# Unread products of the identity on TensorE in the waits of the head, of routing and of the opening of the experts

## The chip, the cores and the metric

The kernel runs on one core of a Trainium2 chip. The metric is the device time of one execution in microseconds. One execution is also profiled; its trace is what is read here.

## What is computed

Two layers of a transformer on 256 tokens of width 2048, in float32. Layer 0 mixes with an mLSTM and a gated linear attention, layer 1 with sparse attention. After each mixer stands a layer norm and a mixture of 16 experts, of which each token takes two, chosen by a router:

```python
for layer in range(DEPTH):
    mix = ab_mixer(h, ...) if layer % 2 == 0 else dsa_mixer(h, positions, ...)
    h = layer_norm(DEEPNORM_ALPHA * h + mix, ...)
    ffn = moe_ffn(h, router_w, router_bias, w_gate, w_up, w_down)
    h = layer_norm(DEEPNORM_ALPHA * h + ffn, ...)
```

## The kernel before

Every engine has a program written out by hand, and the engines wait for one another by semaphores. SyncE (SP) issues the loads, ScalarE (ACT) and VectorE (DVE) split float32 operands into a high and a low part and do the arithmetic between products, GpSimd (POOL) makes constants, TensorE (PE) multiplies. TensorE works through its list in order, so an instruction that waits holds back all that stand behind it.

**Head.** TensorE waits for the identity matrix `ident` (GpSimd, L729), then turns the first two pairs of token blocks as they arrive (`token_pair`, transposes at L794), and then runs `unit(0, 0)`. A *unit* is 12 products of 128x512 (L813, L814, L815) with 256 rows of a weight matrix; it waits for the low part of its weights, which VectorE makes at L1927 out of what ScalarE leaves at L1449. Units are the work of the whole mixer.

**Routing.** `route(lay)` stands at the end of each mixer. It turns the last quarter of the residual rows in two groups of four transposes (L794), the second when VectorE has added the residual (L2190); multiplies it by the router's weights (`route_part`, L878) when ScalarE has copied the turned rows; sums the logits (L1072); and waits for `mask_ready`, that is for VectorE's selection of experts. Then five small products count each expert's slots (L1080 to L1085), from which VectorE works out the slots (L2311), the number of rounds (L2332), the selection matrices `pick` (L2317) and the shares.

**Opening of the experts.** The first pair of experts has nothing gathered yet: TensorE takes its tokens as rows (`tokens_as_rows`, L1109 and L1110), turns the selection (L1155) and the shares (L1157), waits until ScalarE has copied the rows out of PSUM (L1657), turns them back (`turn_rows`, L1117), waits for the copy of that (L1662) and begins the first *step*. A step (`project`, L1137) is 8 products with one slot of expert weights, 12 steps make a pair, 8 pairs a layer. When a step's last product is done, `step_used` lets SyncE load the next step's weights into the slot that comes free; so loads run only as fast as steps release slots. ScalarE's list has two parts of the normalised rows (`h_hi`, L1639) ahead of the copy at L1657, and these wait for VectorE (L2235).

PSUM has eight banks `ps0` to `ps7`; `bank_of` gives each tile of the mixers its bank, and the expert steps use banks 0 to 5 by number.

Of the kernel before, what the change touches and what calls it, by code (L numbers as in the profile page):

```python
# [14 lines left out]
P = 128  # L15
# [84 lines left out]
def tile_banks():  # L100


    banks, pair, turn, apart = [], 0, 0, False
    for stage, count, _ in tile_plan():
        apart = apart or stage == "chunk1_3"
        for i in range(count):
            if not apart:
                banks.append(len(banks) % 8)
            elif stage.startswith("chunk1_") or stage.startswith("out1_"):
                banks.append(2 * pair + i)  # L110
            else:
                banks.append(4 + turn)
                turn = (turn + 1) % 4
        if apart and (stage.startswith("chunk1_") or stage.startswith("out1_")):
            pair = 1 - pair
    return banks


def program(nc, a, out):
    first, drained_by, n = {}, "", 0  # L120
    bank_of = tile_banks()
# [7 lines left out]
    with ctx:  # L129
        def sbuf(name, shape, dt=FP32):  # L130
            return ctx.enter_context(nc.sbuf_tensor(name, shape, dt))
# [40 lines left out]
        ident = sbuf("ident", [P, P])  # L172
# [43 lines left out]
        w_small0, _ = carve(arena, QK_AT, [KT, P])  # L216
        nat, _ = carve(arena, TT * 2 * NH * (DV + 1), [2, TT, BANK])
# [29 lines left out]
        cmf, _ = carve(arena2, o + P, [P])  # L247
# [25 lines left out]
        xc_hi, _ = carve(arena, 0, [KT // 2, BANK])  # L273
        xp_hi, _ = carve(arena, 0, [2, KT, P])
# [3 lines left out]
        last_rows, _ = carve(arena, o - FF, [2, BANK])  # L278
# [46 lines left out]
        QIN, _ = carve(arena, X1_AT + KT * SEQ, [TT, IH + 2, IDH])  # L325
        attn_T, o = carve(arena, ATTN_AT, [AH, SEQ])
        qiT, _ = carve(arena2, 0, [IH // 2 + 1, SEQ])
# [3 lines left out]
        x_full, _ = carve(arena2, o2, [4, 2, SEQ])  # L331
# [22 lines left out]
        ps = [ctx.enter_context(nc.psum_tensor(f"ps{i}", [P, BANK], FP32)) for i in range(8)]  # L354
# [105 lines left out]
        def all_drained(eng, stage):  # L460

            for who in "AD":
                eng.wait_ge(drained[who], drained_by[:first[stage]].count(who))
# [15 lines left out]
        def chunk_stage(lay, c):  # L479


            n_in = len(chunks[lay])
            return f"chunk{lay}_{c}" if c < n_in else f"out{lay}_{c - n_in}"
# [302 lines left out]
        def _(pe):  # L786
            def transposes(stage, i, sources, identity=None):
# [6 lines left out]
                    last = nc.tensor.transpose(t[0:m, n * P:n * P + k], src, ident[0:k, 0:k])  # L794
                last.then_inc(psum_full, 1)

            def unit(lay, n, hi, lo):


                c, e = place(lay, n)  # L800
                stage = chunk_stage(lay, c)
                opens = e == 0
                pe.wait_ge(w_lo_ready, (UNITS[0] if lay == 1 else 0) + n + 1)
                w_l = raw_unit(lay, n)[1].rearrange("p (k n) -> p k n", k=2)
                w_h = high_unit(n).rearrange("p (k n) -> p k n", k=2)
                for tt in range(TT):
                    if opens:
                        drained_before(pe, stage, tt)
                    t = tile(stage, tt)[:, :]
                    for k in range(2):  # L810
                        x_h = hi(2 * e + k, tt)
                        x_l = lo[:, 2 * e + k, tt * P:(tt + 1) * P]
                        nc.tensor.matmul(t, x_h, w_l[:, k, :], start=(opens and k == 0), stop=False)  # L813
                        nc.tensor.matmul(t, x_h, w_h[:, k, :], start=False, stop=False)  # L814
                        last = nc.tensor.matmul(t, x_l, w_h[:, k, :], start=False, stop=(ends_tiles(lay, n) and k == 1))  # L815
                    if ends_tiles(lay, n):
                        last.then_inc(psum_full, 1)
                if not ends_tiles(lay, n):
                    last.then_inc(unit_used, 1)
# [40 lines left out]
            def raw_transposes(lay, c):  # L860


                for tt in range(TT):
                    t = first[f"out{lay}_{c}"] + tt
                    pe.wait_ge(drained["D"], drained_by[:t + 1].count("D"))
                    transposes(f"raw{lay}_{c}", tt, [h[:, tt, (4 * c + k) * P:(4 * c + k + 1) * P] for k in range(4)])

            def route_part(lay, c):


                stage = f"part{lay}_{c}"
                pe.wait_ge(router_scaled, lay + 1)
                t = first[stage] - 1
                for who in "AD":
                    pe.wait_ge(drained[who], drained_by[:t + 1].count(who))
                drained_before(pe, stage, 0)
                for k in range(4):
                    last = nc.tensor.matmul(tile(stage)[32 * k:32 * k + 32, 0:SEQ], scaled_w[:, 4 * c + k, :], rawT[:, k, :],  # L878
                                            start=True, stop=True, skip_group_check=True)
                last.then_inc(psum_full, 1)  # L880
# [46 lines left out]
            def token_pair(half):  # L927


                pe.wait_ge(x_loaded[half], 16)  # L930
                transposes("xT0", half, [mix[:, tt, k * P:(k + 1) * P] for k in (2 * half, 2 * half + 1) for tt in range(TT)])
# [8 lines left out]
            def wait_token_tiles(n):  # L940
                pe.wait_ge(drained["D"], drained_by[:first["xT0"] + n].count("D"))

            pe.wait_ge(ident_ready, 1)
            token_pair(0)
            token_pair(1)
            wait_token_tiles(1)
            unit(0, 0, token_hi, x_lo0)
            token_quad(1)
# [15 lines left out]
            for i in range(2):  # L964
                drained_before(pe, "decay", i)
                for j in range(2):
# [18 lines left out]
                             start=True, stop=True).then_inc(psum_full, 1)  # L985
# [36 lines left out]
            for tt in range(TT):  # L1022
                pe.wait_ge(state_ready, 6 if tt else 3)
                for hp in range(2):
                    i = 2 * tt + hp
                    drained_before(pe, "gO", i)
                    for j in range(2):
# [3 lines left out]
                                         skip_group_check=True)  # L1031
                        for c in ([1] if tt == 0 else [2, 3]):
# [3 lines left out]
                                                    start=False, stop=True, skip_group_check=True)  # L1036
# [25 lines left out]
                out_units(c, 0, 8)  # L1062

            def route(lay):
                raw_transposes(lay, 3)
                route_part(lay, 3)
                stage = f"logit{lay}"
                drained_before(pe, stage, 0)
                t = first[stage] - 1
                pe.wait_ge(drained["D"], drained_by[:t + 1].count("D"))  # L1070
                for tt in range(TT):
                    last = nc.tensor.matmul(tile(stage)[:, tt * NE:(tt + 1) * NE], rparts[:, tt * P:(tt + 1) * P], quarters[:, :],  # L1072
                                            start=True, stop=True)
                last.then_inc(psum_full, 1)

                pe.wait_ge(mask_ready, lay + 1)
                for i in range(2):
                    drained_before(pe, f"pos{lay}", i)
                t = tile(f"pos{lay}", 0)
                nc.tensor.matmul(t[:, 0:NE], before[:, :], chosen[:, 0, :], start=True, stop=True)  # L1080
                nc.tensor.matmul(t[:, NE:2 * NE], ones[:, :], chosen[:, 0, :], start=True, stop=False)
                nc.tensor.matmul(t[:, NE:2 * NE], before[:, :], chosen[:, 1, :], start=False, stop=True).then_inc(psum_full, 1)
                t = tile(f"pos{lay}", 1)
                nc.tensor.matmul(t[:, 0:NE], ones[:, :], chosen[:, 0, :], start=True, stop=False)
                nc.tensor.matmul(t[:, 0:NE], ones[:, :], chosen[:, 1, :], start=False, stop=True).then_inc(psum_full, 1)  # L1085

            def experts(lay):
# [25 lines left out]
                def turn_rows(i, c):  # L1113
                    b = c % 2
                    pe.wait_ge(s["drained"][b], turned_at(i, 2 * (c // 2) + 1))
                    for kk in range(4):
                        last = nc.tensor.transpose(ps[6 + b][:, kk * P:(kk + 1) * P], pair_quad(i, c)[:, kk, :], ident[:, :])  # L1117
                    last.then_inc(s["full"][b], 1)
# [22 lines left out]
                def pair(g, i, first):  # L1141
# [14 lines left out]
                    for tt in range(TT):  # L1156
                        last = nc.tensor.matmul(ps[0][:, SEQ:SEQ + 2], pick8[:, tt, mine].bitcast(FP32), comb_g[:, tt, 2 * i:2 * i + 2],  # L1157
                                                start=(tt == 0), stop=(tt == TT - 1), skip_group_check=True)
                    last.then_inc(s["pT_full"], 1)
                    if opens:  # L1160
                        turn_rows(0, 0)
                    elif i == 0:
                        for k in range(8):
                            gather_tile(g, k)
# [42 lines left out]
                    for st in range(8, STEPS):  # L1207
# [7 lines left out]
                        for jj in range(w.shape[2]):  # L1215
                            j = rows + jj
                            for c in range(w.shape[3] // BANK):
                                for e in range(2):
                                    last = nc.tensor.matmul(ps[2 + 2 * half + c][e * CAP:(e + 1) * CAP, :], hT_e[:, j, e * CAP:(e + 1) * CAP],  # L1219
                                                            w[:, e, jj, c * BANK:(c + 1) * BANK], start=(j == 0), stop=(j == 3),  # L1220
                                                            skip_group_check=True)
# [14 lines left out]
                        pair(g, i, first)  # L1236

                route(lay)
                all_drained(pe, f"xT{lay + 1}" if lay == 0 else f"pos{lay}")
                group(0, True)  # L1240
                pe.wait_ge(routed, lay + 1)
# [4 lines left out]
                for tt in range(TT):  # L1246
                    for c in (2, 3):
                        pe.wait_ge(s["y_ready"], 4 * x + c + 1)
                        if c == 2:
                            pe.wait_ge(s["drained"][tt], n_r * 48 + 4 + 2)  # L1250
                        nc.tensor.matmul(last_bank(tt, c)[:, :], pick_T[:, 1, tt * P:(tt + 1) * P].bitcast(FP32), last_rows[:, c - 2, :],
                                         start=True, stop=True).then_inc(s["full"][tt], 1)
# [1500 lines left out]
```

## Time and profile before

| what | value |
|---|---|
| median of three runs | 1735.87 us (1734.84 to 1739.33) |
| the profiled execution | 1737.88 us |
| its span, first to last instruction | 1736.1 us |
| TensorE busy | 1607.9 us, 93% of the span |
| VectorE, ScalarE busy | 729.0 us, 472.8 us |
| mean granted clock of TensorE | 0.983 |
| read from HBM | 534.82 MB, 309 GB/s over the span |

The busy time of TensorE is pipelined time: a record of 0.39 us may stand at a pitch of 0.23 us from the next, so pitches are read from starts. In the rows below a row of the timeline gives start, duration, engine, line, operation, result and operands, shape and the count of records merged in it; a bracket gives the idle time of that engine before the row and what ended it. A transpose is one record; a product of float32 operands, such as those of L1017, L1080 and L1137, is two records. The granted clock is 1.00 at 2.4 GHz and 0.50 at 1.2 GHz.

### The profile page before, as it was taken

The numbers are of one execution on the slowest core, as the hardware profiler recorded it, in microseconds if no ns is written. First come the engines' busy times: TensorE is split into PE (matmuls) and PEld (weight loads), VectorE is DVE, ScalarE is ACT, GpSimd is POOL, SyncE is SP. The second block draws the span as 40 slices with busy tenths as digits, with TensorE's granted clock in tenths as the row PEclk, the third lists the DMA queues.
The fourth block names the chain that finished last, engine by engine and source line by source line (L and its number), as shares of the span: only waits on it lengthen the run. The fifth ranks groups of instructions, "written<-read, shape, count | busy, mean of one in ns | idle before, by whom it ended". The sixth has DMA issues, their size and how long they took to land.

```text
span 1736.1 us, 18518 instructions
## 1 busy us (share of the span) xinstructions
PE 1607.9 (93%) x7351; PEld 942.0 (54%) x7351; DVE 729.0 (42%) x1233; ACT 472.8 (27%) x711; POOL 19.3 (1%) x38
## 2 busy tenths in 40 slices
PE   8999999997999989988879999999799999998885
PEld 7888887885343335322238788877534333532221
DVE  6675565656122112111147797656712221111015
ACT  5565445433110101000034335554311110100000
POOL 1000000000000000000000000000000000000000
PEclk9999999998999999999999999999899999999998
DMA  9666554785899999999994555539599999999995
GB/s 276 174 185 182 164 165 138 265 339 231 342 384 403 422 415 421 421 422 421 420 345 130 165 170 160 161 128 374 228 376 384 409 421 416 420 421 422 421 419 237
DMA packets 133542, 538.14 MB, mean 310 GB/s; under 512 B 19392, under 2 KB 20032, under 8 KB 87120
## 3 DMA queue, kind: packets, MB, share of 16 engines
q1 hardware_dynamic: 132880, 532.75, 80.9%
q0 software_dynamic: 576, 4.19, 0.6%
q8 instruction: 59, 0.97, 0.2%
q14 instruction: 27, 0.22, 0.0%
HBM read 534.82 MB, written 2.10 MB: 309 GB/s over the span
## 4 chain that ended last, share of the span: by engine, by line
PE 77%; DMA 17%; DVE 4%; ACT 1%; SPq 1%; issue 1%; DVEq 0%
PE ps L1137 19%; PE ps L813 12%; PE ps L815 12%; PE ps L814 12%; PE ps L1219 9%; DMA ring<-in_moe_w_up 6%; DMA ring<-in_moe_w_down 6%; DMA arena<-in_moe_w_down 4%; PE ps L794 2%; PE ps L1125 1%; PE ps L1096 1%; PE ps L1117 1%; PE ps L1109 1%; PE ps L1126 1%; PE ps L1097 1%; PE ps L1110 1%
## 5 line engine op out<-in xcount | busy, mean ns | idle before, releaser
L813 PE MATMUL ps<-w_lo,x_hi 128*128 128x512 f32 x880 | 350.1, 398 | 7.4 <-DVE x_lo L2502 1.8
L1927 DVE TENSOR_TENSOR w_lo<-ring,w_hi 128x1024 fp32r<-128x1024 f32 x224 | 270.3, 1223 | 181.1 <-ACT w_hi L1449 179.5
L814 PE MATMUL ps<-w_hi,x_hi 128*128 128x512 f32 x880 | 343.8, 391 | 0.0
L1449 ACT ACTIVATE w_hi<-ring 128x1024 fp32r<-128x1024 f32 x224 | 235.8, 1059 | 307.9 <-PE ps L815 292.6
L813 PEld LDWEIGHTS ps<-w_lo,x_hi 128*128 128x128 f32 x880 | 166.1, 189 | 46.5 <-issue 8.4
L1219 PE MATMUL ps<-arena 128*64 128x512 f32 x736 | 165.4, 596 | 26.8 <-DMA arena<-in_moe_w_down 14.1
L814 PEld LDWEIGHTS ps<-w_hi,x_hi 128*128 128x128 f32 x880 | 166.1, 189 | 33.6 <-issue 0.5
L1137 PE MATMUL ps<-ring,arena 128*64 128x512 f32 x704 | 159.1, 597 | 21.5 <-DMA ring<-in_moe_w_up 14.6
L815 PE MATMUL ps<-w_hi,h_lo 128*128 128x512 f32 x384 | 150.0, 391 | 0.0
L1137 PE MATMUL ps<-arena,hT 128*64 128x512 f32 x544 | 127.3, 613 | 5.4 <-ACT hT L1662 2.7
L2427 DVE SCALAR_TENSOR_TENSOR arena<-ps,arena 128x512 f32<-128x512 f32 x16 | 12.0, 750 | 261.8 <-PE ps L1137 261.8
L1219 PEld LDWEIGHTS ps<-arena 128*64 128x64 f32 x736 | 52.4, 137 | 127.3 <-issue 92.0
L1137 PE MATMUL ps<-ring,hT 128*64 128x512 f32 x480 | 109.2, 598 | 6.3 <-ACT hT L1662 2.7
L1137 PEld LDWEIGHTS ps<-ring,arena 128*64 128x64 f32 x704 | 47.9, 137 | 122.3 <-issue 85.6
L2385 DVE TENSOR_TENSOR arena<-ps,arena 128x512 f32<-128x512 f32 x104 | 66.9, 685 | 112.3 <-PE ps L1126 112.3
L815 PE MATMUL ps<-w_hi,x_lo 128*128 128x512 f32 x256 | 100.3, 392 | 0.0
L2397 DVE COPY arena<-ps 64x1 f32<-64x1 f32 x32 | 5.0, 156 | 182.8 <-ACT pick_T L1682 182.6
L1137 PEld LDWEIGHTS ps<-arena,hT 128*64 128x64 f32 x544 | 37.3, 140 | 80.0 <-issue 69.1
L815 PEld LDWEIGHTS ps<-w_hi,h_lo 128*128 128x128 f32 x384 | 72.4, 188 | 15.3
L1137 PE MATMUL ps<-arena 128*64 128x512 f32 x320 | 72.5, 597 | 5.3 <-DMA arena<-in_moe_w_gate 5.3
L1671 ACT ACTIVATE y_hi<-ps 128x512 fp32r<-128x512 f32 x60 | 33.8, 597 | 148.2 <-PE ps L1126 94.6
L1219 PE MATMUL ps<-ring,arena 128*64 128x512 f32 x288 | 65.5, 596 | 5.3 <-DMA ring<-in_moe_w_down 5.3
(354 smaller groups left out, 1594.9 us busy)
## 6 DMA issues: line engine op xcount, KB each, us to landing
arena<-in_moe_w_down SPq DMA_DIRECT2D x92, 1024.0 KB, 17.3
ring<-in_moe_w_up SPq DMA_DIRECT2D x44, 2048.0 KB, 19.8
arena<-in_moe_w_gate SPq DMA_DIRECT2D x34, 2048.0 KB, 16.2
ring<-in_moe_w_gate SPq DMA_DIRECT2D x30, 2048.0 KB, 17.6
ring<-in_ab_w_in SPq DMA_DIRECT2D x96, 512.0 KB, 3.7
arena<-in_moe_w_up SPq DMA_DIRECT2D x20, 2048.0 KB, 14.5
ring<-in_moe_w_down SPq DMA_DIRECT2D x36, 1024.0 KB, 14.3
ring<-in_c_w_in SPq DMA_DIRECT2D x64, 512.0 KB, 3.7
```

Of the source, the lines that this page charges most:

```text
L794: last = nc.tensor.transpose(t[0:m, n * P:n * P + k], src, ident[0:k, 0:k])
L813: nc.tensor.matmul(t, x_h, w_l[:, k, :], start=(opens and k == 0), stop=False)
L814: nc.tensor.matmul(t, x_h, w_h[:, k, :], start=False, stop=False)
L815: last = nc.tensor.matmul(t, x_l, w_h[:, k, :], start=False, stop=(ends_tiles(lay, n) and k == 1))
L1096: nc.tensor.matmul(t, h_hi[:, tt, mine], pick8[:, tt, :], start=(tt == 0), stop=False)
L1097: last = nc.tensor.matmul(t, h_lo[:, tt, mine], pick8[:, tt, :], start=False, stop=(tt == TT - 1))
L1137: last = nc.tensor.matmul(ps[bank][e * CAP:(e + 1) * CAP, :], slots, w[:, e, kk, :], start=(k == 0), stop=(k == KT - 1), skip_group_check= ...
L1219: last = nc.tensor.matmul(ps[2 + 2 * half + c][e * CAP:(e + 1) * CAP, :], hT_e[:, j, e * CAP:(e + 1) * CAP], w[:, e, jj, c * BANK:(c + 1) ...
L1449: act.activation(high_unit(n), raw_unit(lay, n)[0], ACT.Copy).then_inc(w_hi_ready, 1)
L1671: act.activation(y_hi[:, c % 2, :], ps[2 + c][:, :], ACT.Copy).then_inc(s["y_hi_ready"], 1)
L1927: v.tensor_tensor(lo, raw, high_unit(n).bitcast(FP32), ALU.subtract).then_inc(w_lo_ready, 1)
L2385: v.tensor_tensor(d, ps[6 + tt][:, :], d, ALU.add).then_inc(s["drained"][tt], 1)
```

## The change

A new function issues products of the identity with itself into a bank that nobody reads before it is written anew. Nothing waits for them, and they signal nothing. They stand in TensorE's list at ten places: three in the head (7, 4 and 1 products), and in each of the two layers five in and behind `route` (3, 4, 4, 20 and 9) and two in the opening (6 and 4). That is 12 + 2 x 50 = 112 products.

```diff
+            def unread(bank, n):
+                for _ in range(n):
+                    nc.tensor.matmul(ps[bank][:, 0:P], ident[:, :], ident[:, :], start=True, stop=True, skip_group_check=True)
...
             def raw_transposes(lay, c):
                 for tt in range(TT):
                     t = first[f"out{lay}_{c}"] + tt
+                    if c == 3 and tt == 1:
+                        unread(bank_of[t - 1], 3)
...
             pe.wait_ge(ident_ready, 1)
+            unread(7, 7)
             token_pair(0)
+            unread(7, 4)
             token_pair(1)
+            unread(7, 1)
             wait_token_tiles(1)
             unit(0, 0, token_hi, x_lo0)
...
             def route(lay):
+                free = bank_of[first[f"out{lay}_3"]]
                 raw_transposes(lay, 3)
+                unread(free, 4)
                 route_part(lay, 3)
+                unread(free, 4)
                 stage = f"logit{lay}"
...
                 last.then_inc(psum_full, 1)
+                unread(free, 20)
                 pe.wait_ge(mask_ready, lay + 1)
...
                     if opens:
+                        unread(2, 6)
                         turn_rows(0, 0)
+                        unread(2, 4)
...
                 route(lay)
+                unread(bank_of[first[f"out{lay}_3"]], 9)
                 all_drained(pe, f"xT{lay + 1}" if lay == 0 else f"pos{lay}")
```

No other engine's list changes. In TensorE's list before, at the very start of the program, the two groups of four transposes of the tokens (source `arena`) stand one behind the other and unit 0 follows them:

```order
L785 UNCONDITIONAL_BRANCH
L794 MATMUL ps<-ident,arena 128x128 x8
L813 MATMUL ps<-w_lo,x_hi 128x512
L814 MATMUL ps<-w_hi,x_hi 128x512
L815 MATMUL ps<-w_hi,h_lo 128x512
```

In the changed list the products of the identity are L800, and the lines below them have moved (L818 to L820 are unit 0):

```order
L785 UNCONDITIONAL_BRANCH
L800 MATMUL ps<-ident 128x128 x7
L794 MATMUL ps<-ident,arena 128x128 x4
L800 MATMUL ps<-ident 128x128 x4
L794 MATMUL ps<-ident,arena 128x128 x4
L800 MATMUL ps<-ident 128x128
L818 MATMUL ps<-w_lo,x_hi 128x512
```

Seven products now stand ahead of the first tokens, four between the two groups and one ahead of unit 0.

The second place is TensorE's list in layer 0 from the turning of the last residual rows (source `h`) to the first rows of tokens; layer 1 is alike. Before:

```order
L794 MATMUL ps<-ident,h 128x128 x8
L878 MATMUL ps<-arena 32x256 x4
L1072 MATMUL ps<-quarters,arena 128x16 x2
L1080 MATMUL ps<-arena,before 128x16
L1081 MATMUL ps<-arena,ones 128x16
L1082 MATMUL ps<-arena,before 128x16
L1084 MATMUL ps<-arena,ones 128x16
L1085 MATMUL ps<-arena,ones 128x16
L1109 MATMUL ps<-h_hi,pick 128x512
L1110 MATMUL ps<-h_lo,pick 128x512
```

In the changed list L885 is the router's part, L1085 the logits, L1094 to L1099 the five small products:

```order
L800 MATMUL ps<-ident 128x128 x3
L794 MATMUL ps<-ident,h 128x128 x4
L800 MATMUL ps<-ident 128x128 x4
L885 MATMUL ps<-arena 32x256 x4
L800 MATMUL ps<-ident 128x128 x4
L1085 MATMUL ps<-quarters,arena 128x16 x2
L800 MATMUL ps<-ident 128x128 x20
L1094 MATMUL ps<-arena,before 128x16
L1095 MATMUL ps<-arena,ones 128x16
L1096 MATMUL ps<-arena,before 128x16
L1098 MATMUL ps<-arena,ones 128x16
L1099 MATMUL ps<-arena,ones 128x16
```

The order of the work itself is the same. Ahead of the product that waits for the mask stand twenty more, and nine behind the five small products, as the next rows show.

The third place is the opening of the experts, up to the first step. In TensorE's list before, the second pair of products that take the tokens as rows is followed by the turning of the selection, of the shares and of the rows:

```order
L1109 MATMUL ps<-h_hi,pick 128x512
L1110 MATMUL ps<-h_lo,pick 128x512
L1155 MATMUL ps<-ident,pick 128x128 x2
L1157 MATMUL ps<-arena,pick 128x2 x2
L1117 MATMUL ps<-ident,hT 128x128 x4
L1137 MATMUL ps<-arena,hT 64x512 x8
```

In the changed list (L1123 and L1124 take the tokens as rows, L1131 turns them, L1151 is the step):

```order
L800 MATMUL ps<-ident 128x128 x9
L1123 MATMUL ps<-h_hi,pick 128x512
L1124 MATMUL ps<-h_lo,pick 128x512
L1123 MATMUL ps<-h_hi,pick 128x512
L1124 MATMUL ps<-h_lo,pick 128x512
L1169 MATMUL ps<-ident,pick 128x128 x2
L1171 MATMUL ps<-arena,pick 128x2 x2
L800 MATMUL ps<-ident 128x128 x6
L1131 MATMUL ps<-ident,hT 128x128 x4
L800 MATMUL ps<-ident 128x128 x4
L1151 MATMUL ps<-arena,hT 64x512 x8
```

Nine products stand ahead of the first rows, six between the rows and their turning, and four between the turning and the first step.

## Rows read from the trace of the kernel before

**Rows 1.** The chain that ended last, on the page: shares of the span by engine.
```profile
PE 77%; DMA 17%; DVE 4%; ACT 1%; SPq 1%; issue 1%; DVEq 0%
```
**Rows 2.** Timeline of the head, TensorE.
```profile
4.63 1.09 PE L794 MATMUL ps<-ident,arena 128*128 128x128 f32 x4 [4.63 <-DMA arena<-in_x]
7.31 1.12 PE L794 MATMUL ps<-ident,arena 128*128 128x128 f32 x4 [1.58 <-DMA arena<-in_x]
8.97 0.76 PE L813 MATMUL ps<-w_lo,x_hi 128*128 128x512 f32 x1 [0.55 <-issue]
...
11.67 0.44 PE L813 MATMUL ps<-w_lo,x_hi 128*128 128x512 f32 x1
...
13.10 1.03 PE L794 MATMUL ps<-ident,arena 128*128 128x128 f32 x8
13.89 0.47 PE L813 MATMUL ps<-w_lo,x_hi 128*128 128x512 f32 x1
...
16.74 1.03 PE L794 MATMUL ps<-ident,arena 128*128 128x128 f32 x8
```
**Rows 3.** Timeline of the head, GpSimd and VectorE.
```profile
1.19 0.29 POOL L729 TENSOR_SCALAR_AFFINE_SELECT ident<-ident 128x128 f32<-128x128 f32 x1 [0.25 <-POOL ident L728]
...
7.65 1.23 DVE L1927 TENSOR_TENSOR w_lo<-ring,w_hi 128x1024 fp32r<-128x1024 f32 x1 [0.56 <-ACT w_hi L1449]
```
**Rows 4.** Timeline near 260 us: products of 128x128, weight loads (PEld), the row behind.
```profile
258.67 1.97 PEld L1017 LDWEIGHTS ps<-arena 128*128 128x128 f32 x16
258.88 1.95 PE L1017 MATMUL ps<-arena 128*128 128x128 f32 x16
260.58 0.48 PE L813 MATMUL ps<-w_lo,x_hi 128*128 128x512 f32 x1
```
**Rows 5.** Timeline of routing and opening in layer 0, TensorE.
```profile
412.39 0.66 PE L794 MATMUL ps<-ident,h 128*128 128x128 f32 x4 [0.55 <-DVE h L2190]
413.78 0.64 PE L878 MATMUL ps<-arena 128*32 128x256 f32 x8 [0.73 <-issue]
415.48 0.59 PE L1072 MATMUL ps<-quarters,arena 128*128 128x16 f32 x4 [1.06 <-DVE arena L2224]
420.58 0.61 PE L1080 MATMUL ps<-arena,before 128*128 128x16 f32 x2 [4.52 <-DVEq L2307]
...
422.31 0.59 PE L1085 MATMUL ps<-arena,ones 128*128 128x16 f32 x2
423.56 0.77 PE L1109 MATMUL ps<-h_hi,pick 128*128 128x512 f32 x1 [0.67 <-DVE pick L2317]
...
428.42 1.12 PE L1117 MATMUL ps<-ident,hT 128*128 128x128 f32 x4 [1.74 <-ACT hT L1657]
430.22 6.02 PE L1137 MATMUL ps<-arena,hT 128*64 128x512 f32 x16 [0.69 <-ACT hT L1662]
...
442.23 3.65 PE L1137 MATMUL ps<-ring,hT 128*64 128x512 f32 x16 [0.69 <-ACT hT L1662]
```
**Rows 6.** The same stretch, VectorE and ScalarE.
```profile
420.52 1.29 DVE L2240 TENSOR_TENSOR h_lo<-h,h_hi 128x512 fp32r<-128x512 f32 x2
422.08 0.19 DVE L2311 SCALAR_TENSOR_TENSOR arena<-ps,arena 128x32 f32<-128x32 f32 x1 [0.28 <-PE ps L1082]
422.94 0.17 DVE L2332 TENSOR_REDUCE rounds_f<-ps 128x1 f32<-128x16 f32 x1 [0.33 <-PE ps L1085]
...
427.79 0.58 ACT L1657 ACTIVATE hT<-ps 128x512 f32<-128x512 f32 x1
```
**Rows 7.** Windows: length, busy of five engines, granted clock, DMA share, GB/s.
```profile
418.00:435.00 17.00, 11.33 (x36) 6.97 (x38) 15.82 (x44) 5.58 (x10) 0.00 (x0) 0.50 0.60 252
429.00:436.00 7.00, 6.31 (x19) 1.75 (x17) 6.85 (x13) 1.86 (x3) 0.00 (x0) 0.57 0.00 0
436.00:470.00 34.00, 31.94 (x144) 12.01 (x143) 2.88 (x5) 5.46 (x10) 0.00 (x0) 1.00 0.97 386
```
**Rows 8.** Timeline of layer 1: its first step on TensorE.
```profile
1251.03 5.21 PE L1137 MATMUL ps<-arena,hT 128*64 128x512 f32 x16 [0.69 <-ACT hT L1662]
```

## The prediction

> **What bounds the kernel now.** I read the chain that ended last first. Three quarters of the span are TensorE's own work and a sixth is weights arriving [rows 1], so time that TensorE loses between pieces of work is worth having if nothing else holds the place. Then I read the granted clock by stretches. From 418 to 435 us it is 0.50, that is 1.2 GHz, though TensorE is busy for 11.33 of these 17.00 us; behind it, from 436 on, it is 1.00 [rows 7]. The reader is to see what went ahead: TensorE had nothing from the end of the logits at about 416 until the mask came at 420.58, a wait of 4.52 us on VectorE [rows 5]. Everything from there to the first step runs at half rate: that step takes 6.02 us where a later one takes 3.65 [rows 5]. Layer 1 has the same in small, 5.21 us [rows 8].
>
> The head is alike. TensorE turns two groups of tokens as they land, with a gap of 1.58 us, and starts unit 0 at 8.97. Its first products have twice the later pitch until 11.67, and the unit takes 13.10 - 8.97 = 4.13 us, the next one 16.74 - 13.89 = 2.85 [rows 2]. (The profile's clock shows no low level there; durations and pitch do.)
>
> Last, the loads. While the first step of layer 0 runs, the DMA share is 0.00: all slots are full, and the step releases the first one. From 436 to 470 us the share is 0.97 [rows 7]. So what the first step gains, the whole following stream of loads gains.
>
> **What the change adds.** 112 products of 128x128 in float32. The same shape stands at L1017: 16 records, that is 8 products, from 258.88 until the next line starts at 260.58, 1.70 / 8 = 0.2125 us each at full clock [rows 4]; I take that, and as the upper price the merged duration with its tail, 1.95 / 8 = 0.244. At half clock the nearest row is the small products of routing: 422.31 - 420.58 for four, 0.43 us each [rows 5], which is also twice 0.2125. All 112 at full clock are 23.8 us, and they must fit into waits.
>
> *Head.* The identity is ready at 1.19 + 0.29 = 1.48 [rows 3] and the tokens come at 4.63 [rows 2]: seven at half clock are 3.0 of 3.15 us. Four transposes at half clock have a pitch of about 0.21, so TensorE is free at about 5.5, and four products end at 7.2, ahead of 7.31. The second group ends at about 8.2 and one product at 8.6, ahead of 8.97. Unit 0 cannot start earlier, because VectorE's low part ends at 7.65 + 1.23 = 8.88 [rows 3]. If the clock is up by then, unit 0 costs 2.85: **-1.28 us**. Lower bound nothing (the rise still comes inside the unit), upper bound about 2 (in an execution where the rise came later than 11.67, the second unit had suffered too).
>
> *Routing.* Three products, 0.64 us, against a wait of 0.55 us plus the tail of the transposes ahead (0.66 of duration, 4 x 0.106 = 0.43 of pitch: 0.23) = 0.78. Four, 0.85, from 412.82 to L878's start at 413.78: 0.96. Four, 0.85, from 414.21 to 415.48: 1.27. Twenty, 4.25, from 415.91 to 420.58: 4.67 [rows 5]. Each fits at 0.2125. At 0.244 the twenty take 4.88 and make the mask's product 0.2 late, the first three and the two fours take 0.73, 0.98 and 0.98, of which one group of four is 0.02 too long. So these cost nothing, at most 0.25 us a layer, as long as the clock stays at 1.00 through them. It stayed there before until 418, with two waits of 0.55 and 0.73 us on the way [rows 5, 7], and now the work is denser.
>
> With the clock held, the five small products take 5 x 0.2125 = 1.06 instead of 2.15. VectorE waits for the third (0.28 us) and the fifth (0.33 us) [rows 6]. Its own `h_lo` keeps it until 420.52 + 1.29 = 421.81; the third product is then done, and the fifth also. Both waits go: VectorE's following list is **0.6 us** earlier (lower bound 0.3, if only one goes). Nine products from 421.64 end at 423.55, where the rows of tokens start now at 423.56 [rows 5]. As `pick` comes up to 0.6 earlier, the nine hold the rows back by that much. It costs nothing, since the rows are not what is late: behind them TensorE waits another 1.74 us for ScalarE's copy [rows 5], and that copy starts at 427.79 [rows 6] because ScalarE's list has the high parts of the next quarter ahead of it, which come from VectorE's list.
>
> *Opening.* Rows, selection and shares at full clock: 4 x 0.24 (2.85 / 12 of a unit) + 2 x 0.106 + 4 x 0.106 = 1.59, until 425.1; six products until 426.4; the copy's release at 428.42 - 0.6 = 427.8. Four transposes then take 0.66 in place of 1.12 to their result, **0.46** less. The four products behind them, 0.85 from 428.25, end at 429.1; the step can start at 430.22 - 0.6 - 0.46 = 429.16. That is the tightest place: 0.06 of slack, and 0.07 late at the upper price.
>
> *First step.* 3.65 in place of 6.02 us, **2.37** less in layer 0, and 5.21 - 3.65 = **1.56** in layer 1 [rows 5, 8]. In another execution, in which the rise comes at another point of the step, that is anything from nothing to 3.65.
>
> Sum: layer 0 0.6 + 0.46 + 2.37 = 3.4; layer 1 0.6 + 0.46 + 1.56 = 2.6; head 1.3; **7.3 us** together. What is late next after the first step is nothing new: SyncE's loads start with its end, and steps and loads follow as before, only earlier.
>
> **A rule weighed.** The loads of the 16 records at L1017 are busy for 1.97 us and the products for 1.95, in the same 2.2 us [rows 4]: they overlap. The Trainium skill, page "TensorE: Matmul & The Clock Gate", section "The mechanism" of its Part 3, states: "LDWEIGHTS overlaps with in-flight MATMULs only when row_grp differs". These products use all rows, so by that rule load and product would take turns. This case's row speaks against it.
>
> **Rivals.**
> - *The weights are the bound anyway.* Behind 436 the loads run at 0.97 [rows 7], and a DMA-bound stream would swallow a faster step. Against it: the stream is empty for 7 us before and starts by this very step [rows 7]. If it holds, only the head's 1.3 is left: 1735.87 - 1.3 = 1734.6.
> - *It helps at some places only.* The head's twelve products with their gaps don't bring the clock up in time, or it falls once more behind the six products, where TensorE still idles about 1.4 us and then only transposes. With one of the two layers' steps still at half rate or the head lost, 3 to 5 us are left: 1731 to 1733.
> - *Slower: the identity's products don't hold the clock.* Nothing in the rows shows that products of zeros and ones do. If it fell at 418 as before, 2.1 / 0.2125 = 10 of the twenty are done and ten more take 4.3: the mask's product 1.7 late. Nine at half clock take 3.9, and the rows start at 422.3 + 2.15 + 3.9 = 428.3, 4.8 late; 3.1 for rows and shares as now (until 428.42 - 1.74 = 426.68) and 2.6 for six products make it 434, four transposes and four products 2.6 more: the step starts at 436.6, 6.4 late. Twice that: 1735.87 + 12.8 = 1748.7. It decides as soon as a product takes over 4.67 / 20 = 0.234 in the wait for the mask. Against it: products of the same kind at L1137 are what brought the clock up at 435 [rows 5, 7].
> - *Slower: load and product take turns*, a mechanism of the weight port: (1.95 + 1.97) / 8 = 0.49 per product. Twenty take 9.8 for 4.67: 5.1 late; nine 4.4, six 2.9, four 2.0 in turn: the step starts at about 438, 8 late, less the faster step (2.4 and 1.6): +6 in each layer less the head's gain, about 1746. [rows 4] deny it. It is what the skill's rule above would make of the change.
>
> **How the numbers follow.** Chances: forecast 0.62, some places only 0.19, weights 0.10, clock not held 0.07, taking turns 0.02. Against its own time the sum gives 1737.88 - 7.3 = 1730.6. The profiled execution is 2.0 over the median of the three runs, from which the sum gives 1728.6. Part of the spread of these runs (4.5 us) may be the point at which the clock rises, which the change takes out of every run, so I take the middle: **1729.6**. The forecast alone spans 1726 (the full 3.65 in each first step, 2 in the head) to 1732 (the upper price at every place). The range 1726 to 1735 also takes in the cases of part gain and of bound weights, and leaves out the slower ones. A measurement of this kernel tells about 0.3% (5.2 us) from no change. Faster than that, under 1730.7: 0.56, most of the forecast; within it 0.35; slower 0.09.
>
> **What would show it.** In the changed profile: granted clock 1.00 from 410 to 440 us and about 1230 to 1260; unit 0 in 2.85 us; the products at 0.21; the mask's product still released by VectorE and not by the products ahead of it; first steps of 3.65; the idle stretch of the loads 3 us shorter; spans of the stages behind unchanged. I am wrong if the steps from 436 on stretch by waits for weights, or if TensorE's waits for the mask, the rows or ScalarE's copies turn into products that still run.

## The result and the profile after

The changed kernel takes 1729.15 us (median of eight runs, 1727.35 to 1732.12) against 1737.05 of eight runs of the kernel before. The ratio is 0.9954, interval 0.9944 to 0.9964: about 8.0 us less (6.3 to 9.7). The profiled execution has a span of 1727.3 us, 8.8 less than the one before.

Granted clock first. These are windows of the changed kernel (length, busy time of TensorE, its weight loads, VectorE, ScalarE and GpSimd, granted clock, DMA share, GB/s): routing and opening of layer 0, the idle stretch of the loads, the 34 us behind the first step, and routing and opening of layer 1.

```profile
416.00:433.00 17.00, 16.27 (x114) 12.19 (x114) 16.38 (x47) 6.61 (x11) 0.00 (x0) 1.00 0.68 272
427.00:432.00 5.00, 5.00 (x26) 2.13 (x24) 4.88 (x10) 1.59 (x3) 0.00 (x0) 1.00 0.02 7
432.00:466.00 34.00, 31.94 (x146) 12.17 (x144) 4.92 (x8) 6.06 (x10) 0.00 (x0) 1.00 1.00 399
1230.00:1247.00 17.00, 16.28 (x114) 12.32 (x114) 16.38 (x48) 6.37 (x11) 0.00 (x0) 1.00 0.68 276
```

Where [rows 7] had 0.50 for 17 us there is 1.00, in both layers. In windows of 1 us the loads stand still for about 5.5 us, from 426.5 to 432, in place of about 9, from 428 to 437, and behind the first step TensorE is busy for the same 31.94 us as in [rows 7].

The head, TensorE's timeline (L800 are the products of the identity, L818 to L820 the unit; the row of PEld is the weight loads of the first seven):

```profile
1.54 3.06 PEld L800 LDWEIGHTS ps<-ident 128*128 128x128 f32 x14 [1.54 <-POOL ident L729]
1.54 3.36 PE L800 MATMUL ps<-ident 128*128 128x128 f32 x14 [1.54 <-POOL ident L729]
4.69 1.06 PE L794 MATMUL ps<-ident,arena 128*128 128x128 f32 x4
5.54 1.61 PE L800 MATMUL ps<-ident 128*128 128x128 f32 x8
7.32 0.66 PE L794 MATMUL ps<-ident,arena 128*128 128x128 f32 x4 [0.17 <-DMA arena<-in_x]
...
8.69 0.47 PE L818 MATMUL ps<-w_lo,x_hi 128*128 128x512 f32 x1 [0.49 <-issue]
...
11.53 1.03 PE L794 MATMUL ps<-ident,arena 128*128 128x128 f32 x8
12.32 0.48 PE L818 MATMUL ps<-w_lo,x_hi 128*128 128x512 f32 x1
```

The first seven run at half clock and end about when the tokens come; the second group of transposes is already at full clock (0.66 us against 1.12 in [rows 2]). Unit 0 takes 11.53 - 8.69 = 2.84 us, and the second unit starts at 12.32 in place of 13.89 [rows 2].

Routing and opening of layer 0, the answer to [rows 5] (L885 the router's part, L1085 the logits, L1094 to L1099 the counts, L1123 the first rows, L1131 their turning, L1151 the step):

```profile
412.28 0.64 PE L885 MATMUL ps<-arena 128*32 128x256 f32 x8
412.85 1.16 PE L800 MATMUL ps<-ident 128*128 128x128 f32 x8
413.88 0.59 PE L1085 MATMUL ps<-quarters,arena 128*128 128x16 f32 x4
414.32 4.71 PE L800 MATMUL ps<-ident 128*128 128x128 f32 x40
418.99 0.40 PE L1094 MATMUL ps<-arena,before 128*128 128x16 f32 x2
...
420.13 2.25 PE L800 MATMUL ps<-ident 128*128 128x128 f32 x18
422.14 0.47 PE L1123 MATMUL ps<-h_hi,pick 128*128 128x512 f32 x1
...
426.04 0.65 PE L1131 MATMUL ps<-ident,hT 128*128 128x128 f32 x4 [0.73 <-ACT hT L1674]
426.53 1.06 PE L800 MATMUL ps<-ident 128*128 128x128 f32 x8
427.52 3.65 PE L1151 MATMUL ps<-arena,hT 128*64 128x512 f32 x16
431.10 0.50 PE L1123 MATMUL ps<-h_hi,pick 128*128 128x512 f32 x1
```

From the logits to the mask's product it is 5.11 us, as before (5.10 [rows 5]): the twenty fit. From there to the turning of the rows it is 7.05 in place of 7.84, from the turning to the step 1.48 in place of 1.80, and the step takes 3.65 in place of 6.02. On VectorE and ScalarE the same stretch reads, against [rows 6] (L2328 works out the slots, L2334 is the first `pick`, L2349 the rounds, L1674 copies the rows, L1679 the turned rows):

```profile
420.13 0.18 DVE L2328 SCALAR_TENSOR_TENSOR arena<-ps,arena 128x32 f32<-128x32 f32 x1
420.36 0.29 DVE L2334 TENSOR_TENSOR pick<-slots,arena 128x128 fp32r<-128x128 f32 x1
420.56 0.17 DVE L2349 TENSOR_REDUCE rounds_f<-ps 128x1 f32<-128x16 f32 x1
...
425.41 0.58 ACT L1674 ACTIVATE hT<-ps 128x512 f32<-128x512 f32 x1
...
426.73 0.60 ACT L1679 ACTIVATE hT<-ps 128x512 f32<-128x512 f32 x1 [0.47 <-PE ps L1131]
```

Both brackets `<-PE ps` of VectorE are gone. In the trace before, the first `pick` stood here:

```profile
422.32 0.29 DVE L2317 TENSOR_TENSOR pick<-slots,arena 128x128 fp32r<-128x128 f32 x1
```

The second unit starts 1.57 us earlier than in the trace before; from the logits to the rows behind the first step it is 3.47 and 2.65 us less in the two layers. That is 7.7 of the 8.8 us by which the spans differ. The rest lies in stretches that the change does not touch: the experts of layer 0 behind that point took 459.6 us in place of 462.1, those of layer 1 461.5 in place of 459.5, and between the layers it was 0.6 less. The table below shows how far the experts vary by chance.

### The profile page after: what moved, and what is told of

The parts are those of the page before. It is cut to its first block, busy times and chain, and to the rows that moved or that the text cites. A ratio compares the mean times of both kernels' runs of the same rounds, so it can differ in the third digit from the quotient of the medians.

```text
span 1727.3 us, 18965 instructions
## 1 busy us (share of the span) xinstructions
PE 1624.2 (94%) x7575; PEld 962.6 (56%) x7575; DVE 728.8 (42%) x1233; ACT 473.7 (27%) x711; POOL 19.6 (1%) x38
## 4 chain that ended last, share of the span: by engine, by line
PE 77%; DMA 17%; DVE 4%; ACT 1%; SPq 1%; issue 0%; POOL 0%; DVEq 0%
PE ps L1151 19%; PE ps L818 12%; PE ps L820 12%; PE ps L819 12%; PE ps L1235 9%; DMA ring<-in_moe_w_up 6%; DMA arena<-in_moe_w_down 6%; DMA ring<-in_moe_w_down 4%; PE ps L794 2%; PE ps L1139 1%; PE ps L1110 1%; PE ps L1123 1%; PE ps L1140 1%; PE ps L1131 1%; PE ps L1111 1%; PE ps L1124 1%
## 5 line engine op out<-in xcount | busy, mean ns | idle before, releaser
L818 PE MATMUL ps<-w_lo,x_hi 128*128 128x512 f32 x880 | 349.3, 397 | 7.3 <-DVE x_lo L2519 1.8
L818 PEld LDWEIGHTS ps<-w_lo,x_hi 128*128 128x128 f32 x880 | 165.6, 188 | 46.2 <-issue 8.1
L1151 PE MATMUL ps<-ring,arena 128*64 128x512 f32 x704 | 159.1, 597 | 21.7 <-DMA ring<-in_moe_w_up 16.0
L820 PE MATMUL ps<-w_hi,h_lo 128*128 128x512 f32 x384 | 149.6, 390 | 0.0
L1151 PE MATMUL ps<-arena,hT 128*64 128x512 f32 x544 | 123.3, 598 | 2.5 <-ACT hT L1679 1.4
L1151 PEld LDWEIGHTS ps<-ring,arena 128*64 128x64 f32 x704 | 47.9, 137 | 122.5 <-issue 85.3
L1151 PE MATMUL ps<-ring,hT 128*64 128x512 f32 x480 | 109.2, 598 | 6.1 <-ACT hT L1679 2.7
L820 PE MATMUL ps<-w_hi,x_lo 128*128 128x512 f32 x256 | 100.2, 392 | 0.0
L820 PEld LDWEIGHTS ps<-w_hi,h_lo 128*128 128x128 f32 x384 | 72.1, 188 | 15.1
L1151 PE MATMUL ps<-arena 128*64 128x512 f32 x320 | 72.5, 597 | 5.2 <-DMA arena<-in_moe_w_gate 5.2
L1151 PEld LDWEIGHTS ps<-arena,hT 128*64 128x64 f32 x544 | 36.4, 136 | 73.6 <-issue 66.2
## 6 DMA issues: line engine op xcount, KB each, us to landing
ring<-in_moe_w_up SPq DMA_DIRECT2D x44, 2048.0 KB, 19.7
```

The costliest lines, as they stand in the source:

```text
L1151: last = nc.tensor.matmul(ps[bank][e * CAP:(e + 1) * CAP, :], slots, w[:, e, kk, :], start=(k == 0), stop=(k == KT - 1), skip_group_check= ...
```

## The experiments

Each kernel is the changed one with other numbers of products; a group with 0 is not issued. Its time is compared with runs of the kernel before on the same chip. Of each profile the table gives the start of the second unit in the head, the stretch from the logits to the rows behind the first step (layer 0, layer 1; before: 436.17 - 415.48 = 20.69), and the experts from there to their last products (layer 0, layer 1).

| kernel | ratio to before | 2nd unit at | logits to 2nd rows | experts behind |
|---|---|---|---|---|
| before | | 13.89 | 20.69, 19.89 | 462.1, 459.5 |
| changed | 0.9954 (0.9944 to 0.9964) | 12.32 | 17.22, 17.24 | 459.6, 461.5 |
| changed, again | 0.9950 (0.9937 to 0.9962) | 12.47 | 17.22, 17.22 | 460.9, 460.6 |
| head only | 0.9986 (0.9978 to 0.9995) | 13.00 | 21.38, 19.82 | 459.5, 460.0 |
| layers only | 0.9963 (0.9951 to 0.9976) | 14.95 | 17.22, 17.23 | 461.3, 460.5 |
| no twenty | 0.9975 (0.9966 to 0.9985) | 12.32 | 19.52, 19.74 | 460.4, 462.7 |
| twenty only | 1.0001 (0.9992 to 1.0010) | 15.12 | 21.59, 20.04 | 459.4, 459.9 |
| routing up to the mask only | 0.9995 (0.9985 to 1.0005) | 14.72 | 19.17, 20.10 | 459.2, 460.8 |
| forty for twenty | 1.0008 (0.9998 to 1.0017) | 12.28 | 21.22, 21.23 | 461.9, 464.1 |
| also between the layers | 0.9950 (0.9936 to 0.9963) | 12.78 | 17.07, 17.09 | 461.1, 460.0 |

**The changed kernel again.**

> The changed kernel once more, beside the others of this group. Time as before it, about 0.9954 of the kernel before. In its trace the stretch from the logits to the end of the first step is 17.2 us in both layers again, since nothing in it hangs on chance once the clock is held; if the 3.4 and 2.6 us of the first trace were chance, it differs by a us or more. The experts behind the first step, which took 459.6 and 461.5 us in the first trace and 462.1 and 459.5 before, should come out anywhere between 459 and 463.

It came out so. With the clock held, the stretch is the same to 0.02 us in four stretches of two traces, and in the kernel with the layers only. Without the products it is 20.69, 19.89, 21.38 and 19.82 (before, and head only): the gain of a layer is between 2.6 and 4.2, 3.2 on the mean of the four, and what varies is the kernel before. Not only the rise of the clock moves from one execution to the next: in layer 0 of the kernel with the head only it had fallen by 415 us, as its window shows, and not at 418 as in [rows 7], so that already the logits ran at half clock and the mask's product stood 5.47 behind them in place of 5.10.

```profile
415.00:435.00 20.00, 12.39 (x41) 7.52 (x43) 18.22 (x54) 6.85 (x12) 0.00 (x0) 0.50 0.62 261
```

The experts behind took 459.2 to 462.7 us in nine of the ten traces (464.1 in one layer of the tenth), in no order that follows the change. So the 2.5 us that layer 0's experts gained and the 2.0 that layer 1's lost in the first pair of traces tell nothing of it.

**The head alone, and the layers alone.** For the first, all fifty products of a layer are set to 0, for the second the twelve of the head. One line of each edit, the second kernel's first:

```diff
-            unread(7, 7)
+            unread(7, 0)
...
-                unread(free, 20)
+                unread(free, 0)
```

> Only the head's twelve products (7, 4, 1); none in routing and opening. If the gain is the clock's level at each place and the places add up: unit 0 in 2.85 us in place of 4.13, every later unit of layer 0's mixer 1.3 to 1.6 us earlier than before, first steps of 5 to 6 us as before, and 1.3 to 1.6 us less in total (about 1735.5 by a median of 1737.05 before). If the loads of the experts are the bound whatever TensorE does ahead of them: the same first 400 us, but no change in total.

> Only the fifty products of each layer; none in the head. Clock: unit 0 in about 4.1 us, granted clock 1.00 through routing and opening, first steps of 3.65 us, the stretch from logits to the end of the first step 3.4 and 2.6 us shorter than in the trace of before, about 6 us less in total (about 1731). If the weights' stream were the bound: the two stretches shorter, but the end of the experts where it was, within 1 us of before.

Both gains reach the end: 0.9986 and 0.9963 are 2.4 and 6.4 us, 8.8 together, against 8.0 for the whole change. The rival of the weights, by which the layers' products gain less than 1 us, falls, and so does its wider form that the head gains nothing either. In the kernel with the layers only, without the head's products, the clock came up much later than in [rows 2]. As there, durations and pitch tell it:

```profile
8.82 0.77 PE L818 MATMUL ps<-w_lo,x_hi 128*128 128x512 f32 x1 [0.61 <-issue]
...
13.65 0.63 PE L820 MATMUL ps<-w_hi,h_lo 128*128 128x512 f32 x1
14.08 1.12 PE L794 MATMUL ps<-ident,arena 128*128 128x128 f32 x8
14.95 0.48 PE L818 MATMUL ps<-w_lo,x_hi 128*128 128x512 f32 x1
```

All of unit 0 ran at half clock here (14.08 - 8.82 = 5.26 us, 0.63 for each product until the last). The second unit starts at 13.89, 14.95, 15.12 and 14.72 in the four kernels without the head's products, mean 14.67, and at 12.53 on the mean of the six with them: the head's gain is 2.1 us on average, not the 1.3 that the one trace before shows. Unit 0 itself starts at 8.9 on the mean of either, so none of the 2.1 comes from its start.

**Without the twenty.**

```diff
-                unread(free, 20)
+                unread(free, 0)
```

> All products but the two groups of twenty in the wait for the mask. If the clock alone matters: it falls to 0.50 in that wait, as before, and the small products run at 0.43 us each. The nine, six and four then begin at half clock (nine take 3.9 us for 2.1), so the rows start up to 3 us later than before; but TensorE is now without a gap from the mask on, so the clock should be up before the first step, which then takes 3.65 us or little more. About 2 us less than before in each layer for the step, less up to 2 us of delay: 1732 to 1735 with the head's 1.5. If the twenty are needed for all of it, the first steps are at 5 to 6 us again and only the head is left: 1735.5.

The clock fell in the wait for the mask, the nine ran at half clock, and that work brought the clock up again before the first step. Windows and timeline of layer 0:

```profile
419.00:425.80 6.80, 6.77 (x30) 6.68 (x31) 5.96 (x17) 0.76 (x2) 0.00 (x0) 0.51 1.02 426
425.90:440.00 14.10, 13.41 (x77) 7.07 (x78) 10.52 (x18) 5.46 (x10) 0.00 (x0) 1.00 0.43 165
```
```profile
421.17 4.19 PE L800 MATMUL ps<-ident 128*128 128x128 f32 x18
425.00 0.77 PE L1123 MATMUL ps<-h_hi,pick 128*128 128x512 f32 x1
...
429.86 3.65 PE L1151 MATMUL ps<-arena,hT 128*64 128x512 f32 x16
```

The nine take 425.00 - 421.17 = 3.83 us and the rows come 3 us later than before (11.08 behind the logits in place of 8.08), but the step takes 3.65. The stretch is 19.5 and 19.7 us. With the head's 2.1 that makes about 3.8 us of gain, and the time says 4.3 (0.9975). The twenty are worth 2.3 and 2.5 us a layer.

**The twenty alone.** All other numbers are set to 0.

> Only the two groups of twenty, none elsewhere. If it is enough to bridge the longest wait, the clock stays at 1.00 to the first step, which takes 3.65 us, and 6 us are won (1731). If the wait for ScalarE's copy behind the shares, then about 3 us long, is also enough to let the clock fall, VectorE's 0.6 to 0.8 us are won in each layer and the first steps run at half rate in part: 5 us or more each, 1 to 2 us less in total (1735 to 1736).

```profile
417.16 6.34 PE L800 MATMUL ps<-ident 128*128 128x128 f32 x40
423.33 0.29 PE L1094 MATMUL ps<-arena,before 128*128 128x16 f32 x2
...
430.04 1.11 PE L1131 MATMUL ps<-ident,hT 128*128 128x128 f32 x4 [3.13 <-ACT hT L1674]
431.84 6.54 PE L1151 MATMUL ps<-arena,hT 128*64 128x512 f32 x16 [0.69 <-ACT hT L1679]
```
```profile
417.20:420.50 3.30, 3.30 (x17) 3.30 (x18) 3.08 (x18) 2.51 (x4) 0.00 (x0) 0.50 1.01 427
420.60:427.40 6.80, 5.64 (x46) 5.19 (x44) 5.37 (x20) 0.37 (x2) 0.00 (x0) 1.00 1.01 426
427.40:437.60 10.20, 6.88 (x18) 2.43 (x20) 9.99 (x17) 3.89 (x7) 0.00 (x0) 0.50 0.20 80
```

Neither of the two cases that I wrote down. The clock fell as the twenty began (the next kernel shows what they lacked) and was 0.50 until 420.5. So they took 6.17 us and came 1.5 too late: the mask's product stands 6.61 behind the logits, in place of 5.10. Then the clock rose. The counts at full clock gave most of the delay back: the turning of the rows stands 13.32 behind the logits, 0.38 later than before (12.94). But the clock fell again in the wait for ScalarE's copy, the first steps took 6.54 and 4.99 us, and nothing is won (1.0001). This is the slower rival of the prediction at work, in one place: products that run at half clock overran their wait.

**Routing up to the mask only.** The head's, the nine, the six and the last four are set to 0; three, four, four and twenty stay.

> Only the products of routing up to the mask (3, 4, 4 and 20); none in the head, none behind the counts (9) and in the opening (6, 4). The dense products ahead of the twenty should hold the clock through the wait, so the mask's product stands 5.1 us behind the logits, not 6.6 as with the twenty alone, and the counts run at full clock, which brings VectorE's list 0.6 to 0.8 us forward. If the nine, six and four are needed, the clock falls in the waits for pick and for ScalarE's copy, the first steps take 5 us or more and 1 to 2 us are won in total (0.9990). If they are not, the steps take 3.65 us and 6 us are won (0.9965).

```profile
421.40 0.40 PE L1094 MATMUL ps<-arena,before 128*128 128x16 f32 x2
...
423.60 0.47 PE L1123 MATMUL ps<-h_hi,pick 128*128 128x512 f32 x1 [0.91 <-DVE pick L2334]
...
428.44 1.11 PE L1131 MATMUL ps<-ident,hT 128*128 128x128 f32 x4 [3.13 <-ACT hT L1674]
430.25 5.28 PE L1151 MATMUL ps<-arena,hT 128*64 128x512 f32 x16 [0.69 <-ACT hT L1679]
```

The three and the two fours are what the twenty needed: the mask's product is 5.11 behind the logits here (421.40 - 416.29). The turning of the rows is at 12.15 behind the logits, as in the changed kernel (12.16) and not as before (12.94). So the 0.79 us on VectorE's list come from the counts at full clock alone, and the nine, which hold the first rows back by 8.26 - 7.31 = 0.95, and the six behind the rows cost the turning nothing. But in the wait of 3.13 us for the copy the clock fell, and the steps took 5.28 and 6.22. Which of the nine, the six and the four it takes to hold it there was not tried one by one.

**Forty for twenty.**

```diff
-                unread(free, 20)
+                unread(free, 40)
```

> The changed kernel with forty products in the place of twenty in each wait for the mask. At 0.22 to 0.23 us each the additional twenty take 4.5 us, and the wait has no room left for them: the mask's product comes 9.6 us behind the logits in place of 5.1 and the first step 3.6 to 4.5 later, though the clock is 1.00 throughout. Over the two layers 7 to 9 us more than the changed kernel, 1.000 of the kernel before. If the products cost nothing at all (the engine skips over them, or the work behind is late for other reasons), the time stays at 0.9954.

```profile
414.30 9.18 PE L800 MATMUL ps<-ident 128*128 128x128 f32 x80
423.31 0.29 PE L1094 MATMUL ps<-arena,before 128*128 128x16 f32 x2
...
431.50 3.65 PE L1151 MATMUL ps<-arena,hT 128*64 128x512 f32 x16
```

Eighty records in 423.31 - 414.30 = 9.01 us, 0.225 us for a product. The mask's product is 9.45 behind the logits and the step 17.64, 4.0 later in each layer, at a clock of 1.00. The time is 10.1 us above the changed kernel of the same group (1739.53 to 1729.42); 8.0 of it are in the two stretches, the rest is within the two intervals.

**Also between the layers.** In both traces of the changed kernel the clock still falls on TensorE's path in the wait for the normalised rows between the layers. (Each also has one step of the experts in part at half clock, behind a wait for weights, at another place in each.) This window of the changed kernel shows it:

```profile
897.50:907.70 10.20, 6.38 (x23) 5.42 (x23) 9.43 (x19) 5.60 (x11) 0.56 (x1) 0.50 0.74 257
```

```diff
-                        unread(2, 4)
+                        unread(2, 3)
...
+                if lay == 0:
+                    unread(2, 22)
                 for b in range(2):
                     pe.wait_ge(s["drained"][b], n_r * 48 + 8)
...
                     hidden_quad(quad + 1)
+                if quad == 0:
+                    unread(bank_of[first["xT1"] + 7], 7)
```

> The changed kernel with the same kind of products in the one place left where the clock falls on TensorE's path: 22 in the wait for the normalised rows between the layers (5.1 us) and 7 between their turning and the first unit of layer 1, and three in place of four ahead of the first step. The clock stays at 1.00 between the layers; the first units of layer 1 take 2.85 us in place of 4.2, 1.2 to 1.5 us less, and the step starts 0.1 us earlier in each layer: 1 to 2 us less than the changed kernel in total, 0.9946 of the kernel before, hardly to be told from 0.9954 by the time but plain in the trace. If the wait there is VectorE's alone, the products end before it and cost nothing; if they overrun it, the first unit starts later than 5.5 us behind the first transposes.

```profile
896.04 5.07 PE L800 MATMUL ps<-ident 128*128 128x128 f32 x44
901.26 1.94 PE L794 MATMUL ps<-ident,arena 128*128 128x128 f32 x16
903.03 1.73 PE L800 MATMUL ps<-ident 128*128 128x128 f32 x14
906.75 0.50 PE L818 MATMUL ps<-w_lo,x_hi 128*128 128x512 f32 x1 [1.99 <-DVE x_lo L2523]
```
```profile
895.00:912.00 17.00, 14.87 (x100) 12.95 (x99) 16.12 (x31) 9.39 (x15) 1.10 (x2) 1.00 0.78 263
```

The clock holds. The 16 transposes take 1.94 us in place of 3.65, which wins nothing: the unit still waits for VectorE (L2523), 5.49 behind the first transpose as in the changed kernel (904.97 - 899.48). The unit itself runs at full clock and takes 2.87 us (909.62 - 906.75) in place of 4.18 (909.15 - 904.97). From the last products of layer 0's experts to the logits of layer 1 it is 336.2 us here, and 337.4 and 337.8 in the two traces of the changed kernel, as foreseen. With three products ahead of the first step in place of four, the step starts 0.15 earlier, 13.49 behind the logits. By time this kernel (1728.07 us) and the changed one (1729.42) have the same ratio, 0.9950: whether it is the faster one stays open by the time.

## Why the prediction was right, and which of its terms missed

- **The cause.** The clock, held at the three places. It is 1.00 where it was 0.50, the places add up, and each loses its gain, or most of it, when its products are left out. The rival that the identity's products don't hold the clock is refuted for the whole set. The twenty alone show the form in which it is real.
- **The head** was mis-sized: 1.28 in the sum, 2.1 on the mean of four traces without and six with the products. The trace before was a lucky one, in which the clock rose at 11.67; in the three others it rose between 13.6 and 14.4, when unit 0 was over or nearly so. The upper bound of 2 and its reason were named, and the sum did not use them. The sentence that unit 0 cannot start earlier did not hold either: it starts at 8.69 in place of 8.97, and these 0.28 us are part of the 1.57 in the first pair of traces. Over the ten traces that is chance.
- **VectorE's list**: 0.6 in the sum, 0.79 measured. The brackets of 0.28 and 0.33 us count idle time only. An instruction that does not wait also starts while the one ahead of it is still ending: L2349 starts 0.20 behind the first `pick` in place of 0.62, that is 0.42 less for a bracket of 0.33.
- **The turning of the rows**: 0.46 in the sum, 0.32 measured. The four products behind it did not fit: I had 0.06 us of slack at 0.2125 each, and they overran by 0.15, which the kernel with three gives back. They took 427.52 - 426.53 = 0.99 us, 0.25 each, a little over even the upper price of 0.244, which had foretold 0.07.
- **The price of a product** is 0.225 at full clock in a long group, between my two bounds and 6% above the one taken: the twenty used 4.50 of their 4.67 us. A group of four with other work right behind it took 0.99, ahead of the router's part and ahead of the first step. Two of the rooms were also less than reckoned: the first transposes last 0.60 and not 0.66, which leaves the three 0.72, and the router's part holds TensorE for 0.57 and not 0.43, which leaves the second four 1.13. Both groups still fitted; the first four held the router's part back by 0.09, which the wait behind it took up.
- **The first step**: 2.37 and 1.56 in the sum, 2.37 and 1.56 measured (6.02 and 5.21 to 3.65), against the very trace from which the sum was made. In other executions of kernels without the opening's products it took 4.99 to 6.54.
- **The weights behind** kept nothing back, as the empty stretch of loads in [rows 7] had said.
- **The rule weighed.** Ahead of the tokens the loads of 14 records are busy for 3.06 us and the products for 3.36, from the same 1.54 on: they overlap, and the forty were 0.225 us each, not 0.49. The trace decides against the rule that load and product of all rows take turns (the Trainium skill, "TensorE: Matmul & The Clock Gate", "The mechanism").
- **The total**, 7.3 forecast and 8.0 (6.3 to 9.7) measured; 1729.6 and 1729.15 us. By the means of the ten traces it is 2.1 + 2 x 3.2 = 8.5. That the time is hit so closely is in part luck. In each layer two misses nearly cancel, 0.19 too little for VectorE's list and 0.14 too much for the turning. And 1729.6 was the middle between two starting points 2.0 apart, taken because the rise of the clock might make up part of the spread. The spread did not shrink: eight runs lie within 4.5 us before and within 4.8 after.

## What to carry to other kernels

Look at what TensorE does behind a wait, not only at the wait: with the clock fallen, the waits of 4.5 us in routing and 1.7 in the opening cost another 3.2 us a layer in work that was on the path. Products that nobody reads brought all of that back here only when every group stood in its wait: without the group in the longest wait 0.8 of the 3.2 came back, and with that group alone nothing. They must also fit the wait at the clock that they will find, since a group at half clock takes twice its room. What a single trace shows of such a loss is one draw: price it over several executions.

## What the runs showed of the hardware

- A product of 128x128 in float32, two records, took 0.225 us in a run of forty at full clock; the same shape at L1017 took 0.2125 [rows 4]. The Trainium skill, "FP8 and Floating Point Precision", "TensorE Precision Notes", gives four passes for float32, and "TensorE: Matmul & The Clock Gate", "Back-to-back issue gap", N / 2.4 + 2.5 ns for an isolated product at full clock, and more, at this width, for one in a stream of loads and products; 4 x 55.8 = 223 ns, an estimate from the four passes and the isolated figure, agrees with the forty and not with L1017.
- The granted clock can fall while TensorE is busy: in the kernel with the twenty alone it was 0.50 from 417.2 to 420.5, and dense products ran there from 417.16 on, behind a stretch of gaps. It rose with no gap in the products at 420.6.
- The transposes follow the clock: four take 0.66 us at full clock and 1.12 at half.
- At the start of a trace the granted clock of the profile is not to be relied on: with the layers only it reads 1.00 from 9 to 12 us, while the products of unit 0 stand 0.43 us apart (9.81 - 9.38) in place of 0.23.
